# First loads of a two-layer trunk in quarters on two queues, x scaled by two engines, the mean of squares one projection later

**Profile.** The page is one execution under the profiler, slowest core; times in us unless marked ns, Lnnn a source line. Parts: engine busy times, 40 slices in busy tenths (PEclk is TensorE's granted clock), DMA queues, the critical chain, the costliest instruction groups (busy, mean ns, idle before and its releaser), DMA issues.

```text
span 1425.4 us, 24795 instructions
## 1 busy us (share of the span) xinstructions
PE 1394.6 (98%) x10390; PEld 1271.4 (89%) x10390; DVE 1141.3 (80%) x1043; ACT 922.9 (65%) x904; POOL 61.1 (4%) x72
## 2 busy tenths in 40 slices
PE   7999999999999999999999999999999999999995
PEld 6899999998889998889988899988998889998893
DVE  6686565568655998888988888888888888888985
ACT  3745444344535777777777777777777777777764
POOL 2030000003011200000000000000000000000030
PEclk9999999999998999999999999999999999999998
DMA  8456765563217999999999999999999999999941
GB/s 341 144 211 230 249 224 198 187 205 138 102 46 315 403 410 395 380 391 369 368 375 394 357 392 394 357 381 385 383 363 383 395 359 384 385 363 384 373 151 46
DMA packets 63582, 438.64 MB, mean 308 GB/s; under 512 B 7550, under 2 KB 7678, under 8 KB 12272
## 3 DMA queue, kind: packets, MB, share of 16 engines
q1 hardware_dynamic: 58752, 422.60, 77.9%
q10 hardware_dynamic: 3568, 10.57, 2.2%
q0 software_dynamic: 1152, 3.88, 0.8%
HBM read 431.44 MB, written 9.04 MB: 309 GB/s over the span
## 4 chain that ended last, share of the span: by engine, by line
PE 96%; DVE 1%; POOL 1%; ACT 1%; issue 1%; DMA 0%; DVEq 0%; ACTq 0%; SPq 0%; POOLq 0%
PE ps L1887 43%; PE ps L1909 22%; PE ps L1591 11%; PE ps L1614 5%; PE ps L1505 3%; PE ps L1653 2%; PE ps L1537 2%; PE ps L1756 1%; PE ps L1894 1%; PE ps L1700 1%; PE ps L1520 1%; POOL hn L1441 1%; PE ps L1728 1%; PE ps L1866 0%; DMA ring<-in_lru_w_in 0%
## 5 line engine op out<-in xcount | busy, mean ns | idle before, releaser
L1267 DVE TENSOR_TENSOR w_lo<-ring,w_hi 128x2048 fp32r<-128x2048 f32 x336 | 767.4, 2291 | 102.1 <-ACT w_hi L674 101.3
L674 ACT CAST w_hi<-ring 128x2048 fp32r<-128x2048 f32 x336 | 641.0, 1911 | 148.4 <-PE ps L1887 148.3
L1887 PE MATMUL ps<-w_hi,xg_hi 128*96 128x256 f32 x1792 | 248.3, 281 | 1.2 <-DVE xg_lo L1273 1.2
L1887 PE MATMUL ps<-w_hi,xg_lo 128*96 128x256 f32 x1792 | 240.5, 277 | 0.0
L1887 PE MATMUL ps<-w_lo,xg_hi 128*96 128x256 f32 x1792 | 240.5, 276 | 0.0
L1887 PEld LDWEIGHTS ps<-w_hi,xg_lo 128*96 128x96 f32 x1792 | 214.7, 161 | 0.0
L1887 PEld LDWEIGHTS ps<-w_lo,xg_hi 128*96 128x96 f32 x1792 | 214.6, 161 | 0.0
L1887 PEld LDWEIGHTS ps<-w_hi,xg_hi 128*96 128x96 f32 x1792 | 212.8, 161 | 1.3 <-DVE xg_lo L1273 1.3
L864 DVE TENSOR_TENSOR w_lo<-ring,w_hi 128x2048 fp32r<-128x2048 f32 x56 | 130.1, 2325 | 73.8 <-ACT w_hi L487 73.7
L487 ACT CAST w_hi<-ring 128x2048 fp32r<-128x2048 f32 x56 | 106.7, 1907 | 98.3 <-PE ps L1591 87.4
L1909 PE MATMUL ps<-w_lo,ht_hi 128*96 128x512 f32 x448 | 124.8, 400 | 0.0
(11 more groups left out here) (285 smaller groups left out, 1243.5 us busy)
## 6 DMA issues: line engine op xcount, KB each, us to landing
ring<-in_moe_w_gate SPq DMA_DIRECT2D x112, 1024.0 KB, 7.2
ring<-in_moe_w_up SPq DMA_DIRECT2D x112, 1024.0 KB, 7.1
ring<-in_moe_w_down SPq DMA_DIRECT2D x112, 1024.0 KB, 7.3
ring<-in_ffn_w_gate SPq DMA_DIRECT2D x14, 1024.0 KB, 4.9
ring<-in_ffn_w_up SPq DMA_DIRECT2D x14, 1024.0 KB, 5.1
ring<-in_ffn_w_down SPq DMA_DIRECT2D x14, 1024.0 KB, 4.9
ring<-in_lru_w_in SPq DMA_DIRECT2D x7, 1024.0 KB, 12.4
ring<-in_attn_w_qkv SPq DMA_DIRECT2D x6, 1024.0 KB, 4.8
```

The lines of the kernel that those rows point to most:

```text
L674: nc.scalar.copy(w_hi[:, (SPLITS + n) % PARTS], ring[:, s]).then_inc(hi_done, 1)
L1267: V.tensor_tensor(w_lo[:, part], ring[:, ORDER_MOE[n % SLOTS]], w_hi[:, part].bitcast(F32), ALU.subtract).then_inc(lo_done, 1)
L1887: mm = nc.tensor.matmul(ps[0:CAP, c % 2, m * CHF:(m + 1) * CHF], xs[a][:, k], w[b][:, k], start=(k == 0 and (a, b) == (0, 0)), stop=(k == ...
```

**Starting point.**

| | us |
|---|---|
| median of 3 runs | 1427.83 (1426.93 to 1427.84) |
| profiled execution | 1427.31 |
| its span, first to last instruction | 1425.4 |
| PE busy in it | 1394.6 (98%) |
| VectorE busy | 1141.3 (80%) |
| ACT busy | 922.9 (65%) |

**Computes.**

```python
def rmsnorm(t, g):
    tf = t.astype(jnp.float32)
    tf = tf * lax.rsqrt(jnp.mean(tf * tf, axis=-1, keepdims=True) + EPS)
    return (tf * g.astype(jnp.float32)).astype(t.dtype)

def rglru_mixer(h, w_in, conv_w, conv_b, w_a, b_a, w_x, b_x, lam, w_out):
    proj = h @ w_in                                  # 1024 -> 2048
    y_branch, x_branch = jnp.split(proj, 2, axis=-1)
    y_branch = jax.nn.gelu(y_branch, approximate=True)
    xc = conv_b + sum(xp[:, k:k + S] * conv_w[k] for k in range(CONV_WIDTH))   # four taps
    xb = xc.reshape(B, S, N_RNN_BLOCKS, RNN_BLOCK)
    r = jax.nn.sigmoid(jnp.einsum('bsnc,ncd->bsnd', xb, w_a).reshape(B, S, D_RNN) + b_a)
    i = jax.nn.sigmoid(jnp.einsum('bsnc,ncd->bsnd', xb, w_x).reshape(B, S, D_RNN) + b_x)
    log_a = -LRU_C * r * jax.nn.softplus(-lam)
    ...
    return (hs.astype(h.dtype) * y_branch) @ w_out
```

**Patch.** The first weight tile comes in four quarters of 256 KB on SP's queue. x comes in four quarters of 256 KB on ACT's queue, behind `par`. ACT scales the even chunks of x and VectorE the odd ones. PE takes the first projection quarter by quarter. The constants and positions are issued by ACT after its last scaling. PE does `mean_square(0)` after the second projection, not after the first. ACT runs two dummy activations: one with Exp at the start, and one with Tanh ahead of `gates(0)`.

```diff
-            load_x(0)
-            halves = [a.rearrange("p (k c) -> p k c", c=CHF) for a in (ring[:, slot_of[0], :], w_in[D // CHF])]
-            sp.dma_start(halves[0][:, 0:4], halves[1][:, 0:4]).then_inc(x0_low, 16)
-            load_x(1)
-            sp.dma_start(halves[0][:, 4:KC], halves[1][:, 4:KC]).then_inc(loaded[slot_of[0]], 16)
+            for m in range(4):
+                load_first(m)
...
             act.dma_start(par[:, :], params).then_inc(par_in, 16)
-            act.dma_start(cst[:, :], consts[:, 0:NCONST]).then_inc(cst_in, 16)
-            with nc.allow_non_contiguous_dma(reason="a position per partition"):
-                act.dma_start(pos_i, positions.rearrange("a (b p) -> p (a b)", p=P)).then_inc(pos_in, 16)
+            for m in range(4):
+                act.dma_start(h[:, 2 * m:2 * m + 2], x.rearrange("p (c t) -> p c t", c=KC)[:, 2 * m:2 * m + 2]).then_inc(x_in[m], 16)
...
+            act.wait_ge(warm_ready, 1)
+            nc.scalar.activation(warm, warm, ACT.Exp)
+            act.wait_ge(par_in, 16)
+            for c in range(0, KC, 2):
+                act.wait_ge(x_in[c // 2], 16)
+                nc.scalar.activation(u_raw[:, c], h[:, c], ACT.Copy, scale=param("mix0", c)).then_inc(u_raw_ready[0], 1)
+            act.dma_start(cst[:, :], consts[:, 0:NCONST]).then_inc(cst_in, 16)
+            with nc.allow_non_contiguous_dma(reason="a position per partition"):
+                act.dma_start(pos_i, positions.rearrange("a (b p) -> p (a b)", p=P)).then_inc(pos_in, 16)
             act.wait_ge(lam_exp, 1)
...
-            for c in range(KC):
-                act.wait_ge(x_in[c // 4], 16)
-                nc.scalar.activation(u_raw[:, c], h[:, c], ACT.Copy, scale=param("mix0", c)).then_inc(u_raw_ready, 1)
...
             act.wait_ge(bias_half, 1)
+            nc.scalar.activation(warm, warm, ACT.Tanh)
             gates(0)
...
+            for c in range(1, KC, 2):
+                dve.wait_ge(x_in[c // 2], 16)
+                V.tensor_scalar(u_raw[:, c], h[:, c], param("mix0", c), None, ALU.mult).then_inc(u_raw_ready[1], 1)
...
             project_first()
-            pe.wait_ge(cst_in, 16)
-            mean_square(0)
             for p in range(1, 4):
                 arrived(p)
                 project_lru(p)
+                if p == 1:
+                    pe.wait_ge(cst_in, 16)
+                    mean_square(0)
```

More of the change, by code:

```diff
@@ L259, in trunk @@
         loaded = [sem(f"loaded{s}") for s in range(SLOTS)]
-        x_in, par_in, cst_in, pos_in = [sem("x_in_low"), sem("x_in_high")], sem("par_in"), sem("cst_in"), sem("pos_in")
+        x_in, par_in, cst_in, pos_in = [sem(f"x_in{m}") for m in range(4)], sem("par_in"), sem("cst_in"), sem("pos_in")
         out_sem = sem("out_sem")
@@ L267, in trunk @@
             sem(n) for n in ("hn_ready", "late_squares", "mean_squares", "token_root", "token_rstd_ready"))
-        u_raw_ready, projected, x0_low = sem("u_raw_ready"), sem("lru_projected"), sem("first_half_loaded")
+        u_raw_ready, projected, first_in = [sem("u_raw_by_act"), sem("u_raw_by_dve")], sem("lru_projected"), [sem(f"first_part{m}_loaded") for m in range(3)]
         x_scaled, tap_done, conv_done = sem("x_scaled"), sem("first_tap_done"), sem("conv_done")
@@ L275, in trunk @@
         angle_ready, sin_ready, zero_ready = sem("angle_ready"), sem("sin_ready"), sem("zero_ready")
+        warm_ready = sem("warm_ready")
         u_ready, rstd_ready = sem("u_ready"), sem("rstd_ready")
@@ L380, in _, with load_first @@
         def _(sp):
-            def load_x(m):
-                sp.dma_start(h[:, 4 * m:4 * m + 4], x.rearrange("p (c t) -> p c t", c=KC)[:, 4 * m:4 * m + 4]).then_inc(x_in[m], 16)
+            def load_first(m):
+                ks = slice(2 * m, 2 * m + 2)
+                sp.dma_start(first_cols[0][:, ks], first_cols[1][:, ks]).then_inc(first_in[m] if m < 3 else loaded[slot_of[0]], 16)
             w_in, w_out = lru_w_in[0], lru_w_out[0]
@@ L402, in load_dense @@
                     sp.dma_start(as_columns(s), columns(w, c0)).then_inc(loaded[s], 16)
-            load_x(0)
-            halves = [a.rearrange("p (k c) -> p k c", c=CHF) for a in (ring[:, slot_of[0], :], w_in[D // CHF])]
-            sp.dma_start(halves[0][:, 0:4], halves[1][:, 0:4]).then_inc(x0_low, 16)
-            load_x(1)
-            sp.dma_start(halves[0][:, 4:KC], halves[1][:, 4:KC]).then_inc(loaded[slot_of[0]], 16)
+            first_cols = [a.rearrange("p (k c) -> p k c", c=CHF) for a in (ring[:, slot_of[0], :], w_in[D // CHF])]
+            for m in range(4):
+                load_first(m)
             for k, (kind, w, c0) in enumerate(early):
@@ L519, in high_u @@
                 nc.scalar.activation(u_hi[:, c], h[:, c], ACT.Copy, scale=param("ffn0", c)).then_inc(u_hi_ready, 1)
+            act.wait_ge(warm_ready, 1)
[7 more added lines that the diff above has]
+                act.dma_start(pos_i, positions.rearrange("a (b p) -> p (a b)", p=P)).then_inc(pos_in, 16)
             act.wait_ge(lam_exp, 1)
             nc.scalar.activation(lt[:, 8:16], lt[:, 0:8], ACT.Exp, scale=-1.0).then_inc(lam_exp, 1)
-            act.wait_ge(par_in, 16)
-            for c in range(KC):
-                act.wait_ge(x_in[c // 4], 16)
-                nc.scalar.activation(u_raw[:, c], h[:, c], ACT.Copy, scale=param("mix0", c)).then_inc(u_raw_ready, 1)
             act.wait_ge(mean_ready, 1)
@@ L817, in _ @@
             V = nc.vector
+            V.memset(warm, 0.0).then_inc(warm_ready, 1)
             V.memset(zero[:, :], 0.0).then_inc(zero_ready, 1)
@@ L1434, in squares @@
                     if s == 0:
-                        pool.wait_ge(x_in[c // 4], 16)
+                        pool.wait_ge(x_in[c // 2], 16)
                     else:
@@ L1510, in project_first @@
                 col = ring[:, slot_of[0], :].rearrange("p (k c) -> p k c", k=KC)
-                for ks in (range(4), range(4, KC)):
-                    if 0 in ks:
-                        pe.wait_ge(x0_low, 16)
+                for m in range(4):
+                    ks = range(2 * m, 2 * m + 2)
+                    if m < 3:
+                        pe.wait_ge(first_in[m], 16)
                     else:
@@ L1518, in project_first @@
                             if f == 0:
-                                pe.wait_ge(u_raw_ready, k + 1)
+                                pe.wait_ge(u_raw_ready[k % 2], k // 2 + 1)
                             mm = nc.tensor.matmul(ps[:, 4 * f, 0:T], col[:, k, f * P:(f + 1) * P], u_raw[:, k],
```

**Forecast.** PE, busy for 98% of the span, bounds the kernel, and the y branch's start counts. +5.9 (mean of squares late) - 2.5 (table, VectorE's wait) + 2.1 (clock) = +5.5 us: 1433.3 us, range 1430 to 1436.5.

**Outcome.** New time over old: 1.0048, so close to no change.

| | before | changed |
|---|---|---|
| median of six runs | 1427.84 us (1426.93 to 1429.15) | 1434.62 us (1433.38 to 1435.92) |
| profiled execution, span | 1427.31, 1425.4 | 1433.84, 1432.0 |
| ratio of the times | | 1.0048, 95% interval 1.0036 to 1.0060 |

The changed kernel is slower by 6.8 us (6.6 us in the spans of the profiled executions). The forecast was 1433.3 us, range 1430 to 1436.5, slower.

What follows compares the result with a forecast made beforehand.

Steps and rivals of the forecast that it cites:

- Start of PE: First matmul, after quartered loads and one scaling: at about 6.2, by 1.0 us sooner; bounds 5.5 and 7.2.
- No stall in the first projection: Last quarter of x may land at 11 or 12 us; PE reaches it only at about 14, so no stall.
- Constants: Issued behind ACT's last scaling at about 12, there by 19 to 20; PE asks at 22.7, so they cost nothing.
- VectorE's price and waits: Four scalings at most 0.42 us each, small chain ending about 20, hidden; four earlier waits of 1.16 us for taps.
- Mean of squares: On PE after the second projection: starts at 22.7 instead of 16.83, making the norm's chain 5.9 us later.
- What is given back: Before first_tap(3) on ACT: the early tangent table and VectorE's 0.37 us give back 2.5 of the 5.9 us.
- Clock: PE's thin stretch in the gates lets its clock fall to 1.2 GHz, costing 2.1 us (least zero, most 5).
- Sum: Whole kernel: +5.9 - 2.5 + 2.1 = +5.5 us, median 1433.3 us; chance 0.56.
- the one in which the clock holds: PE's clock stays up through the thin stretch in the gates: +3.4 us, 1431.2; chance 0.18.
- The rival in which x comes no sooner than 7.2: At the first loads, x behind par on the second queue gains nothing; everything 1.0 later, 1434.3; chance 0.08.
- The point at which the delay begins to cost: Norm's chain: a delay of 2.5 us, mean of squares at 19.3, is taken up by ACT's old table load.

Runs made afterwards that it cites:

- the filled waits: Changed kernel with ten extra unread float32 matmuls in PE's waits, 7 after gate 2 and 3 after gate 3: 1431.92 us against 1427.87, ratio 1.0027.
- the second experiment: Changed kernel with mean_square(0) back after the first projection, constants still issued late: 1435.37 us against 1427.87, ratio 1.0050.
- the half dose: Kernel before with mean_square(0) after the first eight calls of the second projection: 1429.03 us against 1428.34, ratio 1.0010.

**Why the prediction was right.**

The place, the mechanism and the sign hold, and the time lies in the range, 1.3 us above the forecast. The two large terms, the delay and the clock, both came out 0.9 us too small, so the nearness of the sum isn't owed to errors of theirs that cancel; only the 0.5 us that come back behind the y branch were not foreseen and help it. The y branch itself was put at 50 to 52 and began at 53.72. By its steps:

- **Start of PE.** Forecast 6.2, measured 6.57. The first quarter of x was there at 5.9 rather than 5.7. Right within 0.4 us.
- **No stall in the first projection.** Wrong. The last quarter of x was put at 11 or 12 and landed at 14.3, the third at 11.2, and PE was ready for the last one before it landed. The projection took 16.75 - 6.57 = 10.2 us instead of the 9.63 assumed. The stall differs between executions: PE waited 0.2 us at this place in the run with the mean of squares early, 0.49 without the Tanh, 0.97 with the constants first, and not at all with the filled waits. The step that failed is the rate of ACT's queue beside SP's. The forecast added up bytes for the first quarter and took at least half the common rate for what came later; measured, the last quarter took 3.1 us for 256 KB, a fifth of the 0.42 MB in a microsecond that all queues moved.
- **Constants.** Forecast "there by 19 to 20". They were issued at 14.3, not at 12, and landed 7.8 us later, at 22.1, which is slow again for 490.5 KB. The cost was nothing, as said, since PE asked at 23.65, but the slack was 1.5 us and not 3, and the second experiment shows what it costs when it is gone.
- **VectorE's price and waits.** Its scalings took 0.35 to 0.81 us, not at most 0.42; its small chain still ended at 19.6, and nothing waited for it. The four waits of 1.16 us are a misreading: three lie between 17.97 and 37.81, and the fourth is the 3.35 us in the earlier trace rows. The argument from them, that the chain has no slack, stands.
- **Mean of squares.** Forecast 5.9 us late, measured 6.8 (23.65 against 16.83): 0.4 from the start and 0.55 from the longer projection. The term was right in kind and 0.9 us too small.
- **What is given back.** Forecast 2.5, measured 2.65 (first_tap(3) 4.17 us late, 45.28 against 41.11). The size was right, the name was not. The text put it down to the early table load; without the dummy Tanh the time is the same. With the chain this late PE's first gate is ready long before ACT gets to it, and the table load follows first_tap(2) either way.
- **Clock.** Forecast 2.1, measured 2.96 in the rows, and 2.7 by the run with the filled waits. It fell early enough to take in all of gates 3 to 7, where the nearest row had only 16 records in it. The wait before gate 4 was 0.90 us instead of the 2.4 expected, since gate 3 itself took 2.05 us at the low clock. That is also why PE waited 4.5 us in all and not 5 to 6.
- **Sum.** 6.8 - 2.65 + 2.96 = 7.1 us at the y branch, 6.6 at the end, for a forecast of 5.5.

Of the rivals, the one in which the clock holds was made by hand with the filled waits and gave 1431.9 (forecast 1431.2). The rival in which x comes no sooner than 7.2 was half true: PE started sooner, but the last quarter came later than thought. The point at which the delay begins to cost was put at 2.5 us; the half dose, 3.3 us late, cost 0.7, which agrees with it.

**What to carry to other kernels.**

Before a small step is moved behind a large one to spare an engine a wait, look at the chain that hangs on the small step: if another engine waits for it with no slack, the wait comes back longer, at another place. An engine that is busy for 98% of the span can still be the one that has to wait, and here PE's longer waits were paid a second time through its clock (2.96 us). Loads that are postponed belong to the same sum: what needs them can then no longer be moved forward. And one profile's span is a poor measure of a few microseconds: look at the point that the change can reach, here the start of the y branch, and at the median of many runs.

**What the runs showed of the hardware.**

- The two queues shared the engines very unevenly. In the changed kernel the last two quarters of x, 256 KB in 2 KB rows on ACT's queue, landed 3.1 us apart (11.18 and 14.29) beside 1 MB weight tiles in 8 KB rows on SP's queue: 0.08 MB in a microsecond, while the total was about 0.42. In the run with the constants first, these (490.5 KB, 3.8 KB a row) landed 3.7 us behind the last quarter: 0.13 MB in a microsecond. Two queues that take turns row by row would give 2 / (2 + 8), a fifth, and 3.8 / (3.8 + 8), a third, which fits both. No run varied the size of a row, so this reading isn't shown.
- In four kernels PE waited 3.5 to 3.6 us behind gates 0 to 2 and, after four records, 0.9 to 1.7 us more (as changed, mean late alone, old loads, no Tanh). In the course of these waits the granted clock went down to 0.50, and the next 16 records took 6.65, 5.13, 6.55 and 5.92 us. With waits of 0.6 and 1.4 us it stayed at 1.00, and they took 3.69.
- 13 bfloat16 matmuls of 512 columns over one row of zeros, 5.7 us, left the first projection at 9.1 us (9.9 in the same kernel without them). 12 float32 records of 256 columns over 128 rows of ones, 4.7 us, brought it to 7.4. The two differ in rows, values, type and columns, and no run separates these.
- ACT's table load took 1.28 us each time, with the next activation right behind it and none of ACT's time lost ahead of it (first_tap(2) ends at 41.90, the load starts at 41.91).
